# First loads of a diffusion layer: token pair and modulation slabs first, key weights cast on chip

**Profiler page.** One profiled execution on the slowest core, in us unless ns is written; L12 is line 12 of the kernel. 1 busy time (PEld: TensorE's weight loads), 2 busy tenths in 40 slices (PEclk: granted clock), 3 DMA queues, 4 the chain that ended last, 5 costly groups with the idle time before them and its releaser, 6 DMA issues.

```text
span 908.2 us, 14424 instructions; the slowest of 8 cores (898.9 to 908.2 us)
## 1 busy us (share of the span) xinstructions
PE 815.4 (90%) x4656; PEld 394.1 (43%) x4656; DVE 447.4 (49%) x1057; ACT 366.9 (40%) x653; POOL 318.5 (35%) x337
## 2 busy tenths in 40 slices
PE   0179999989975999998989999999999999999995
PEld 0145455545543444344444444444444444444442
DVE  3467515656766755666624424442364511343435
ACT  3499556677556434434323212222122211122122
POOL 0046325454567354444510123202242233233341
PEclk9999999989999899999999999999999999999998
DMA  8987603930074134132451362244006070034233
GB/s 245 292 258 189 158 12 100 179 113 7 10 115 96 32 48 48 33 51 52 71 91 25 64 123 41 53 93 93 1 1 139 27 160 0 23 107 150 72 115 139
DMA packets 49824, 82.33 MB, mean 91 GB/s; under 512 B 29259, under 2 KB 35531, under 8 KB 48086
## 3 DMA queue, kind: packets, MB, share of 16 engines
q1 hardware_dynamic: 44422, 54.14, 21.5%
q0 software_dynamic: 5328, 27.27, 17.0%
HBM read 93.72 MB, written 8.39 MB: 112 GB/s over the span
## 4 chain that ended last, share of the span: by engine, by line
PE 76%; DVE 7%; ACT 7%; DMA 5%; issue 3%; POOL 1%; SPq 1%; DVEq 0%; ACTq 0%; POOLq 0%
PE P L989 51%; PE P L560 12%; PE P L1253 6%; DMA wt<-ada_w 4%; ACT tm L967 2%; DVE vb L1004 2%; PE P L676 2%; PE P L456 1%; DVE tm L815 1%; DVE cm L941 1%; ACT st L892 1%; PE P L620 1%; PE P L933 1%; PE P L934 1%; PE P L801 1%
## 5 line engine op out<-in xcount | busy, mean ns | idle before, releaser
L989 PE MATMUL P<-xmt,vb 128*128 128x512 bf16 x1280 | 283.1, 379 | 2.7 <-DVE wt L1152 1.8
L989 PEld LDWEIGHTS P<-xmt,vb 128*128 128x128 bf16 x1280 | 124.5, 98 | 152.5 <-issue 3.6
L560 PE MATMUL P<-wt,xmt 128*128 128x512 bf16 x688 | 163.0, 389 | 5.7 <-ACT xmt L482 3.4
L989 PE MATMUL P<-xmt,wt 128*128 128x512 bf16 x512 | 118.3, 383 | 1.5 <-ACT tm L967 1.5
L560 PEld LDWEIGHTS P<-wt,xmt 128*128 128x128 bf16 x688 | 65.8, 100 | 84.3 <-issue 15.0
L1155 POOL TENSOR_TENSOR kz<-tm,wt 128x1024 bf16<-128x1024 f32 x16 | 45.7, 2857 | 161.3 <-DVE wt L1152 161.3
L989 PEld LDWEIGHTS P<-xmt,wt 128*128 128x128 bf16 x512 | 49.7, 99 | 59.3 <-issue 4.4
L1232 DVE SCALAR_TENSOR_TENSOR tm<-tm,P 128x512 f32<-128x512 f32 x32 | 22.0, 688 | 87.5 <-PE P L989 87.5
L989 PE MATMUL P<-vb,wt 128*128 128x512 bf16 x256 | 60.0, 387 | 5.5 <-DVE vb L1004 5.5
L1234 POOL TENSOR_TENSOR st<-st,tm 128x512 bf16<-128x512 bf16 x32 | 39.8, 1245 | 65.8 <-DVE tm L1232 65.8
L1108 DVE TENSOR_TENSOR wt<-P,wt 128x512 f32<-128x512 f32 x32 | 22.2, 693 | 80.9 <-ACT wt L1107 60.0
(11 more groups left out here) (163 smaller groups left out, 1109.7 us busy)
## 6 DMA issues: line engine op xcount, KB each, us to landing
kz<-x SPq DMA_DIRECT2D x24, 512.0 KB, 8.1
wt<-x SPq DMA_DIRECT2D x24, 512.0 KB, 4.3
vb<-w_conv POOLq DMA_DIRECT2D x16, 512.0 KB, 7.4
out<-wt SPq DMA_DIRECT2D x15, 512.0 KB, 3.6
st<-ada_w SPq DMA_DIRECT2D x2, 2048.0 KB, 13.9
wt<-ada_w SPq DMA_DIRECT2D x2, 2048.0 KB, 28.6
vb<-w_mix POOLq DMA_DIRECT2D x8, 512.0 KB, 8.7
cm<-rope SPq DMA_DIRECT2D x33, 64.0 KB, 3.2
```

The source lines that it names most:

```text
L560: ins = e.matmul(pf(bank)[:, 0:wid], lhsT=lhs_x(ch, k), rhs=w[:, k, c0_:c0_ + wid], start=(k == 0), stop=(k == 7))
L989: ins = e.matmul(pf(bank), lhsT=lhs(k), rhs=rhs(k), start=(k == 0), stop=(k == 7))
```

**Old kernel.**

- time, median of 3 runs: 910.59 us (909.9 to 910.84)
- profiled execution, its own time: 909.72 us
- its span, slowest core: 908.2 us (cores 898.9 to 908.2)
- TensorE, VectorE, ScalarE, GpSimd busy: 90%, 49%, 40%, 35% of the span
- DMA, mean over the span: 91 GB/s
- chain that ended last: TensorE 76%, VectorE 7%, ScalarE 7%, DMA 5% (4% of it `ada_w`)

**Reference program.**

```python
mod_x = silu(c) @ ada_w + ada_b                  # (B, 3D): shift, scale, gate
xm = rmsnorm(x, norm_w) * (1 + sc_x) + sh_x      # D = 1024; the same for the 256 context tokens
parts_x, (q, k, v) = split_heads(xm @ w_in, rotary=True)
ret = bidir_retention(q, k, v, lg_f, lg_b, s0_f, s0_b)
y = merge_branches(parts_x, ret, ...)            # convolution branch, gates, output projection
out = rmsnorm(x + g_x * y, final_norm_w)
```

**Change tried.** All loads of the start go through SP, in the order: first token pair, `dpn`, four modulation slabs, `wk` as two float32 parts of 1 MB each, the ropes of the first pair, the second token pair. The parts lie where the first slab was, so their loads wait for its cast. They are cast by VectorE and ScalarE. The first pair is squared before the first slab is cast; the first part of `wk` is cast before the modulation vector is finished, the second after the first pair is modulated.

```diff
+        wkf = [buf(f"wkf{i}", ST + i * 8192, [128, 2048], F32) for i in range(2)]
...
-        P.dma("sp", lambda e: e.dma_start(out=dpn, in_=dpn_d[:, :]), "dpn", writes=["dpn"])
-        for i in range(3):
-            ada_load(i)
-        P.dma("pool", lambda e: e.dma_start(out=wk, in_=wk_d.rearrange("p (k c) -> p k c", k=8)), "wk", reads=["adaf2"], writes=["wk"])
+        def wk_load(q):
+            P.dma("sp", lambda e: e.dma_start(out=wkf[q], in_=wk_d[:, q * 2048:(q + 1) * 2048]), f"wkf{q}", writes=[f"wkf{q}"])
+
+        def wk_cast(q):
+            v = wk[:, 4 * q:4 * q + 4, :].rearrange("p k c -> p (k c)")
+            own(f"wk{q}d", WGB + q * 4096, 2048)
+            own(f"wk{q}a", WGB + q * 4096 + 2048, 2048)
+            P.op("dve", lambda e: e.tensor_copy(out=v[:, 0:1024], in_=wkf[q][:, 0:1024]), reads=[f"wkf{q}"], writes=[f"wk{q}d"])
+            P.op("act", lambda e: e.activation(out=v[:, 1024:2048], in_=wkf[q][:, 1024:2048], func=AF.Copy), reads=[f"wkf{q}"], writes=[f"wk{q}a"])
...
         load2(0)
+        P.dma("sp", lambda e: e.dma_start(out=dpn, in_=dpn_d[:, :]), "dpn", writes=["dpn"])
+        for i in range(4):
+            ada_load(i)
+        sq2(0)
+        ada_cast(0)
+        ada_mm(0, 7, 0)
+        wk_load(0)
+        wk_load(1)
         rope2(0)
-        ada_load(3)
         load2(1)
         rope2(1)
-        ada_cast(0)
-        ada_mm(0, 7, 0)
+        scale2(0)
         ada_cast(1)
         ada_mm(1, 7, 0)
         mask_tables()
         ada_cast(2)
         ada_mm(2, 7, 0)
-        sq2(0)
-        scale2(0)
         ada_cast(3)
         ada_mm(3, 7, 0)
         load2(2)
         load2(3)
+        wk_cast(0)
         modT_part((0, 1), "modT", 7, 0)
...
         f_tp(other[0])
         f_aff(other[0])
+        wk_cast(1)
         sq2(1)
         scale2(1)
```

**Effect.** About level: a run takes 0.21% less time than it did.

The changed kernel takes 908.45 us (median of 20 runs) where the kernel before takes 910.59 us; the ratio is 0.9979 with a 95% interval of 0.9972 to 0.9987. That is 1.9 us (0.0021 of 910.59), between 1.2 and 2.5 us. Executions in which the cores of a die ran at a lower granted clock are left out of every ratio here.

The account below looks back on a forecast made before the run. The prediction took the first loads to bind the kernel until about 53 us. The second pair, landing near 48 us, would start its squares and transposition 0.4 us earlier, less some tenths if products slow: 910.2 us, between 908.2 and 912.2.

Parts of the forecast that it names:

- the first loads bind the kernel: Start of the kernel: until about 53 us it is bound by the first loads.
- the loop behind hands any shift on: Behind the first loads: the pairs go round in a loop of engines that hands any delay or gain through to the end.
- the freed slab: Start: without the converting load beside it, the fourth slab lands near 38 us at about 320 GB/s, 3.5 us earlier.
- The term that was short: Second pair: it lands near 48 us behind the key weights, so its squares start 0.4 us earlier, at most 2 us.
- The step that was mis-sized: Second pair: lands near 48 us; before, squares started at 48.33 us and the transposition, waiting for the scaling, at 53.02.
- the 320 assumed: Queue behind the first 28 us: 1 MB of tokens brought forward and the fourth slab load at about 320 GB/s.
- The bound that the prediction named, at most 2 us: Second pair's squares and transposition: at most 2 us earlier if the loads run at the highest rates seen.
- slow products behind the gap of TensorE: TensorE before the second pair's transposition: a longer gap may make the next products as slow, giving some tenths back.
- a queue of 290 GB/s: Loads with all cores loading: second pair lands near 50 us; with slow products 912.6 us; slower by over 0.2%: chance 0.14.

**Why the prediction was right in kind and short in one term.**

**What bounds the start.** The prediction said that the first loads bind the kernel until the second token pair is transposed, and that the loop behind hands any shift on. It does. With 1 MB more ahead of the second pair, that pair was transposed 3.1 us later and the loop ended 3.3 us later. In the changed kernel the transposition comes 1.74 us earlier than before (50.99 against 52.73 us, mean of the cores), the loop ends 1.53 us earlier, and the time falls by 1.9 us (1.2 to 2.5).

**The main cause.** Before, GpSimd's converting load of the key weights was released when the third modulation slab landed, while the first token pair and the fourth slab were still to come on SP's queue. From 31 to 41.5 us the two queues split the DMA engines, 51.4% to 47.7% of their time, and SP's queue moved 157 GB/s; in the changed kernel it had the engines to itself and moved 326 GB/s (30.5 to 36.7 us). The fourth slab, behind which the modulation and the first transposition stand, was cast at 41.30 us in the mean of the cores; after the change it is cast at 36.91 us. With the key weights alone moved to SP behind the slab, it was cast at 37.40 us and the ratio was 0.9965 (0.9943 to 0.9987). With the converting load merely held back until the slab was in, the slab was cast at 37.72 us; the time did not fall there (1.0016, 0.9999 to 1.0034), because the key weights then landed late and the edit held up later tokens.

The Trainium skill, "DMA: Bandwidth & Descriptors", section "Queues, rings and completion order", says that each DMA engine takes turns between the queues that have work for it, a packet at a time. The trace of the kernel before agrees, if the packets that the profile counts are the ones meant: from 32 us, when the converting load's packets first show, to 41.5 us its queue has 113 packets and SP's 123 on core 7. They are not equal shares of time: the converting packets took 56.8% of it for 0.93 MB, SP's 43.3% for 1.36 MB.

**What the prediction credited too narrowly.** It put the freed slab down to taking the converting load away. Moving the first pair ahead is enough too: with the converting load back and the rest of the change kept, the ratio was 0.9970, because the load is then released 3.1 us later, by a third slab with less behind it (fourth slab cast at 37.08 us). Released one slab earlier still, with the pair just as far ahead, it made the kernel slower than before (1.0018, 1.0008 to 1.0027), with the slab cast at 43.52 us. The two parts do the same thing, and their gains do not add: either alone gave no less than both together (0.9979).

**The term that was short.** The prediction let the key weights land near 44.5 us (their second part was cast from 44.04 us in the mean of the cores) and the second pair near 48 us, so that its squares could start 0.4 us earlier than before, and gave 910.2 us. The second pair was transposed 1.74 us earlier, and the measured 908.45 us lie near the lower end of the range given (908.2 to 912.2).

The step that was mis-sized is the one from the landing of the second pair to its transposition. A pair is two loads. Before, ScalarE squared the two chunks one behind the other without a wait, and the transposition came 4.68 us behind the start of the first squares (52.73 less 48.05 us, means). The prediction kept that distance, from a time when the whole pair is in. After the change ScalarE squares the first chunk from 45.96 us while the second lands; on four cores it then still waits 0.17 to 0.59 us for the second, which it squares from 47.35 us in the mean. The transposition comes 3.64 us behind the start of the second squares (50.99 less 47.35), as it did before (52.73 less 49.09). So up to 1.04 us (4.68 less 3.64) of the 1.34 us missed lie in this overlap.

The rest, 0.3 us or more, is an earlier landing. The loads before the pair ran at 326 to 328 GB/s in place of the 320 assumed, and part of what follows a slab is already in when the slab is complete (before, SP's queue moved 2.72 MB from 28 to 41.5 us, where the first pair, two ropes and the fourth slab are 3.3 MB). So the fourth slab itself came near 36.8 us and not at 38. The bound that the prediction named, at most 2 us, is about what came, but in part by luck: it was meant for loads at the highest rates seen, 350 GB/s and more, which did not come, and it did not count the overlap.

**What was lost on the way.** Of the 4.39 us that the first transposition gained (44.21 to 39.82 us), 2.65 us were gone at the second (1.74 us left): the second pair is now last in the queue, and ScalarE waits for its first chunk, 0.39 to 1.86 us on every core, besides making the two casts of 1.06 us. As the prediction said, some tenths more go in the next round: at the third pair's transposition 1.52 us are left (58.97 to 57.45 us), at the end of the loop 1.53 us. It had thought of slow products behind the gap of TensorE. On four of the eight cores there is also a new wait, of 0.21 to 0.51 us, for the tokens of the third pair; no run tells the two apart. The stronger danger that it named, a queue of 290 GB/s, did not come.

**What stays open.** With the key weights alone moved, the loop ended 0.76 us earlier than in the changed kernel (100.81 against 101.57 us). The two intervals of the ratio overlap, and the runs do not tell why the second pair comes sooner there.

**What to carry to other kernels.**

Where several first loads race, ask for each what else shares the DMA engines until it lands, and count the bytes that are still ahead of the one that is waited for: a load on another queue does not stand behind it but beside it. One queue in the order of need keeps such a load behind (0.9979 here); so does a later release of it (0.9970 with the release 3.1 us later), if that release does not hold back something else. And once the first wait is shorter, the next load in the queue binds: price that one before the change is counted as a gain.

**What the runs showed of the hardware.**

The converting load of 2 MB of float32 into 1 MB of bfloat16 was slow even when it was nearly alone. In the run that released it behind the fourth slab, this is what the queues moved in 38 to 49.2 us:

```profile
DMA packets 534, 1.54 MB, mean 137 GB/s; under 512 B 67, under 2 KB 323, under 8 KB 404
...
q0 software_dynamic: 144, 1.05, 53.0%
...
q1 hardware_dynamic: 388, 0.46, 11.7%
```

The profile counts 1.05 MB for it, the size written. It held 53.0% of the engines' time and took 10.20 us from issue to landing. The same 2 MB as plain float32 loads, in the changed kernel, arrived behind the fourth slab within 7.2 us: the cast of the slab starts at 36.80 us, that of the second part at 44.02 us.

The first packets of the converting load showed well behind its issue: none by 33 us where it was issued at 30.55 us.

The first eight products of the loop take 3.2 to 3.6 us in the kernels before and after, and eight take 1.89 us from 61.48 us on in the changed kernel on core 2, though the granted clock reads full (the 2.4 GHz level) in both stretches. The first stand behind 4.02 us of idle TensorE there. The stretches 44 to 50 and 59 to 62 us there (length, TensorE busy and instructions, granted clock, DMA share, GB/s):

```profile
44.00:47.00 3.00, 1.40 (x4) 1.00 0.98 346
...
47.00:50.00 3.00, 1.79 (x5) 1.00 0.99 311
...
59.00:62.00 3.00, 3.00 (x16) 1.00 0.97 287
```

The rows leave open what slows them.
